# Thirteen permanent weight buffers, and the small operands that made room for them

### Which function is being tuned?

```python
def hybrid_mixer(x, w_in, b_gates, w_sc_conv, mh_gain, w_out):
    proj = jnp.einsum('bsd,dn->bsn', x, w_in)     # 3 x 1024 conv, 4 x 1024 mLSTM, 8 gates
    c_b, c_c, c_h, q, k, v, o, gates = jnp.split(proj, splits, axis=-1)
    y_conv = c_b * causal_dwconv(c_c * c_h, w_sc_conv)
    ...
    h = mlstm_chunkwise(q, k, v, i_pre, f_pre)     # 4 heads of 256
    h = head_layer_norm(h, mh_gain)
    h = jax.nn.sigmoid(o) * h
    y = jnp.concatenate([y_conv, y_mlstm], axis=-1)
    return jnp.einsum('bsd,de->bse', y, w_out)

def conv_ffn(x, w_up, w_ffn_conv, b_ffn_conv, w_down):
    hid = jnp.einsum('bsd,df->bsf', x, w_up)       # 2048 -> 11264
    hid = causal_dwconv(hid, w_ffn_conv, b_ffn_conv)
    val, gate = hid[..., :D_FF], hid[..., D_FF:]
    return jnp.einsum('bsf,fd->bsd', jax.nn.silu(gate) * val, w_down)

x = layer_norm(alpha * x + mixer(x), ln1_g, ln1_b)
x = layer_norm(alpha * x + ffn(x), ln2_g, ln2_b)
```

### What does the change do?

- Thirteen tile buffers are there from start to end instead of seven and the changing early ones, and four more from tile 73 on.
- The buffer `x_rows` is gone: the token rows are loaded into `z` itself, in two parts, on ScalarE's DMA queue, and the residual add works in place. `z`, `hn`, `hid_tok` and `z2` move to the region of `ext_raw` and `staged`.
- `ones` is a memset, `head_rows` a copy of the identity's first rows, so that the constants are 320 KB shorter.
- The rows of the second norm come from memory in their final form (1 MB, in four parts) after the last weight has been issued, instead of 32 KB that TensorE spreads and ScalarE copies.
- The last scores tile is half as long (0.5 MB): its other 64 tokens are taken from `ext_raw`, which is on the chip already. Its split is two operations on each engine in place of one.

```diff
-RAW, EARLY, LATE, LAST, SPLIT = 7, 4, 4, 2, 4
-SLOTS = RAW + EARLY + LATE + LAST
-EARLY_TO = (CC // 2 + 1, OUT // 2 + 6, V // 2 - 4, N_TILES)
-LATE_FROM, LAST_FROM = OUT // 2 + 5, OUT // 2 + 12
-FROM = [0] * RAW + [0] * EARLY + [LATE_FROM] * LATE + [LAST_FROM] * LAST
-TO = [N_TILES] * RAW + list(EARLY_TO) + [N_TILES] * (LATE + LAST)
+RAW, LATE, SPLIT = 13, 4, 4
+SLOTS = RAW + LATE
+LATE_FROM = OUT // 2 + 9
 SLOT = []
 for _n in range(N_TILES):
-    _free = [k for k in range(SLOTS) if FROM[k] <= _n < TO[k]]
+    _free = range(RAW if _n < LATE_FROM else SLOTS)
     SLOT.append(min(_free, key=lambda k: (max((m for m in range(_n) if SLOT[m] == k), default=-1), k)))
...
-        x_rows = at("x_rows", [TOK, D], RB)
-        z = at("z", [TOK, D], RB + 8192)
...
+        z = at("z", [TOK, D], RC + 12928)
...
@@ load (SyncE)
                 if n == LATE_FROM:
                     sp.wait_ge(half_done, CC)
-                if n == LAST_FROM:
-                    sp.wait_ge(half_done, OUT)
-                    sp.wait_ge(conv_turned, 6)
                 if BEFORE[n] is not None:
                     sp.wait_ge(half_lo, 2 * BEFORE[n] + 2)
...
+                elif n == S // 2 + 3:
+                    sp.dma_start(raw[SLOT[n]][:, 0:HW], tile(n)).then_inc(raw_in[SLOT[n]], 16)
                 else:
                     sp.dma_start(raw[SLOT[n]][:, :], tile(n)).then_inc(raw_in[SLOT[n]], 16)
...
-                if n == CC // 2 + 2:
-                    sp.wait_ge(half_lo, 2 * EARLY_LAST[0] + 2)
-                    sp.dma_start(x_rows[:, :], x_tok).then_inc(x_in, 16)
-                if n == OUT // 2 + 9:
-                    sp.wait_ge(y_turned, 2)
-                    sp.dma_start(ln2_in[:, :], ln2_small).then_inc(ln2_in_ready, 16)
                 load(n)
+            sp.wait_ge(half_done, UP_END[PAIRS - 1, 1] + 1)
+            for first, end in LN2_PARTS:
+                sp.dma_start(ln2_rows[first:end, :, :], ln2_rep[first:end, :, :]).then_inc(ln2_in, 16)
...
@@ GpSimd
+            pool.memset(ones[:, :], 1.0).then_inc(filled, 1)
...
@@ split (ScalarE; VectorE alike, with subtract)
+                if n == S // 2 + 3:
+                    hi = w_hi[s][:, :].rearrange("p (k t) -> p k t", k=8)
+                    early = raw[SLOT[n]][:, 512 * (i % 2):512 * (i % 2) + 512].rearrange("p (k t) -> p k t", k=8)
+                    act.activation(hi[:, :, 0:OWN], early, ACT.Copy)
+                    act.activation(hi[:, :, OWN:P], ext_raw[:, 8 * (i % 2):8 * (i % 2) + 8, 0:OWN], ACT.Copy).then_inc(half_hi, 1)
+                    return
...
-            def keep_ln2():
-                for j in range(4):
-                    act.wait_ge(ln2_spread, j + 1)
-                    act.activation(ln2_rows[:, j // 2, 512 * (j % 2):512 * (j % 2) + 512], ps[:, 2 + j % 2, :],
-                                   ACT.Copy).then_inc(ln2_kept, 1)
...
+            def load_x():
+                act.wait_ge(conv_turned, 6)
+                act.dma_start(z[0:OWN, :], x_tok[0:OWN, :]).then_inc(x_in, 16)
+                act.dma_start(z[OWN:TOK, :], x_tok[OWN:TOK, :]).then_inc(x_in, 16)
...
+                if i == CC + 13:
+                    load_x()
                 if i == UP + 2:
-                    keep_ln2()
                     ln1()
...
@@ add_z (VectorE)
-                dve.wait_ge(x_in, 16)
-                dve.scalar_tensor_tensor(z[:, cols], x_rows[:, cols], ALPHA, ps[0:TOK, n % 2, :], ALU.mult,
+                dve.wait_ge(x_in, 32)
+                dve.scalar_tensor_tensor(z[:, cols], z[:, cols], ALPHA, ps[0:TOK, n % 2, :], ALU.mult,
...
@@ VectorE, at half 7
+                    dve.tensor_copy(head_rows[:, :, :], ident[0:HEADS, 0:HEADS].unsqueeze(2).broadcast_to([HEADS, HEADS, P]))\
+                        .then_inc(heads_ready, 1)
...
@@ TensorE
-            def spread_ln2():
-                pe.wait_ge(ln2_in_ready, 16)
-                for j in range(4):
-                    if j >= 2:
-                        pe.wait_ge(ln2_kept, j - 1)
-                    pe.matmul(ps[:, 2 + j % 2, :], ln2_in[:, P * j:P * j + P], ln2_in[:, 512:1024], start=True,
-                              stop=True).then_inc(ln2_spread, 1)
...
                 if i == UP - 1:
-                    spread_ln2()
                     for b in range(4):
                         turn_x1(b)
```

More of the change, by code:

```diff
@@ L88 @@
 ALPHA_AT = UP + 4
-RAW, EARLY, LATE, LAST, SPLIT = 7, 4, 4, 2, 4
-SLOTS = RAW + EARLY + LATE + LAST
-EARLY_TO = (CC // 2 + 1, OUT // 2 + 6, V // 2 - 4, N_TILES)
-LATE_FROM, LAST_FROM = OUT // 2 + 5, OUT // 2 + 12
-FROM = [0] * RAW + [0] * EARLY + [LATE_FROM] * LATE + [LAST_FROM] * LAST
-TO = [N_TILES] * RAW + list(EARLY_TO) + [N_TILES] * (LATE + LAST)
+RAW, LATE, SPLIT = 13, 4, 4
+SLOTS = RAW + LATE
+LATE_FROM = OUT // 2 + 9
 SLOT = []
 for _n in range(N_TILES):
-    _free = [k for k in range(SLOTS) if FROM[k] <= _n < TO[k]]
+    _free = range(RAW if _n < LATE_FROM else SLOTS)
     SLOT.append(min(_free, key=lambda k: (max((m for m in range(_n) if SLOT[m] == k), default=-1), k)))
-EARLY_LAST = [max(m for m in range(EARLY_TO[e]) if SLOT[m] == RAW + e) for e in range(EARLY - 1)]
 USES = [SLOT[1:n + 1].count(SLOT[n]) for n in range(N_TILES)]
@@ L107 @@
 CONST, CONSTS = {}, 0
-for _name, _rows, _shape in (("ident", P, (P,)), ("order", EXT, (2, EXT)), ("tri", P, (P,)), ("ones", P, (P,)),
-                             ("causal", P, (TOK,)), ("head_rows", HEADS, (HEADS, P)), ("wg", P, (KD, 8)), ("bg", P, (8,)),
+for _name, _rows, _shape in (("ident", P, (P,)), ("order", EXT, (2, EXT)), ("tri", P, (P,)),
+                             ("causal", P, (TOK,)), ("wg", P, (KD, 8)), ("bg", P, (8,)),
                              ("valid", P, (WB,)), ("halo", P, (1,)), ("cw", P, (8, 3)), ("gain", P, (8,)),
@@ L116, with build @@
     CONSTS += -(-_size // 8) * 8
-WR = 16512
-RA = WR + (RAW - 2) * TW * 4 + SPLIT * 2 * HW * 4
+LN2_PARTS = ((0, 96), (96, 111), (111, 118), (118, P))
+SCRATCH = 64
+WR = SCRATCH + 128
+RA = WR + 7 * TW * 4 + SPLIT * 2 * HW * 4
 RT = RA + 34816
 RB = RT + 2 * TW * 4
-RC = RB + 32768
+RC = RB + 4 * TW * 4
 SBUF_END = 229368
-def build(nc, x_ext_t, x_tok, x_scores, x_sums, w_all, const_in, ln2_small, out):
+def build(nc, x_ext_t, x_tok, x_scores, x_early, x_sums, w_all, const_in, ln2_rep, out):
     ctx = ExitStack()
@@ L134, in sem @@
             return ctx.enter_context(nc.semaphore(name))
-        raw_at = [WR + 8192 * i for i in range(RAW - 2)] + [RT, RT + 8192]
-        raw_at += [RB + 8192 * i for i in range(EARLY)] + [RA + 8192 * i for i in range(LATE)]
-        raw_at += [RC + 8192 + 8192 * i for i in range(LAST)]
+        raw_at = [WR + 8192 * i for i in range(7)] + [RT + 8192 * i for i in range(6)]
+        raw_at += [RA + 8192 * i for i in range(LATE)]
         raw = [at(f"raw{i}", [P, TW], offset) for i, offset in enumerate(raw_at)]
-        w_hi = [at(f"w_hi{i}", [P, HW], WR + 8192 * (RAW - 2) + 8192 * i, F32R) for i in range(SPLIT)]
-        w_lo = [at(f"w_lo{i}", [P, HW], WR + 8192 * (RAW - 2) + 8192 * i + 4096, F32R) for i in range(SPLIT)]
+        w_hi = [at(f"w_hi{i}", [P, HW], WR + 8192 * (7 + i), F32R) for i in range(SPLIT)]
+        w_lo = [at(f"w_lo{i}", [P, HW], WR + 8192 * (7 + i) + 4096, F32R) for i in range(SPLIT)]
         qg_hi = at("qg_hi", [P, KD, HT + 8], RA, F32R)
@@ L162, in build @@
         p_lo = at("p_lo", [P, WB, HT], RC + 8704, F32R)
+        hn = at("hn", [TOK, W_ML], RC + 8704)
+        z = at("z", [TOK, D], RC + 12928)
+        hid_tok = [[at(f"hid_tok{i}{s}", [TOK, 512], RC + 12928 + 4096 * i + 2048 * s) for s in range(2)] for i in range(2)]
+        z2 = at("z2", [P, D // 2], RC + 12928 + 4096)
         h_t = at("h_t", [P, 4 * RING, 2, OWN], RC, F32R)
@@ L173, in build @@
         x1_lo = at("x1_lo", [P, KD, TOK], YT + 4224, F32R)
+        ln2_rows = at("ln2_rows", [P, 2, D // 2], YT)
         sig_o = at("sig_o", [TOK, W_ML], YT + 8448)
         ff = [[at(f"ff{i}{s}", [P, 4, OWN], YT + 8448 + 2048 * i + 1024 * s) for s in range(2)] for i in range(2)]
-        ln2_in = at("ln2_in", [8, 1024], YT + 8448)
         CO = YT + 12544
@@ L184, in const @@
             return columns.rearrange("p (a b) -> p a b", a=shape[0]) if len(shape) == 2 else columns
-        ident, order, tri, ones, causal, head_rows = (
-            const(n) for n in ("ident", "order", "tri", "ones", "causal", "head_rows"))
+        ident, order, tri, causal = (const(n) for n in ("ident", "order", "tri", "causal"))
         wg, bg, valid_c, halo_c, cw, gain_c, ln1_c, fc, eps = (
             const(n) for n in ("wg", "bg", "valid", "halo", "cw", "gain", "ln1_c", "fc", "eps"))
-        GA = CO + 4 * CONSTS
+        ones = at("ones", [P, P], CO + 4 * CONSTS)
+        head_rows = at("head_rows", [HEADS, HEADS, P], CO + 4 * CONSTS + 512)
+        GA = CO + 4 * CONSTS + 2560
         gate = at("gate", [P, WB, 8], GA)
@@ L222, in build @@
         ext_in, ext_h, ext_l = sem("ext_in"), sem("ext_h"), sem("ext_l")
```

(48 more changed lines are left out.)

### Where does the old version spend its time?

The page is one execution under the profiler, slowest core; times in us unless marked ns, Lnnn a source line. Parts: engine busy times, 40 slices in busy tenths (PEclk is TensorE's granted clock), DMA queues, the critical chain, the costliest instruction groups (busy, mean ns, idle before and its releaser), DMA issues.

```text
span 703.9 us, 8348 instructions; the slowest of 8 cores (695.1 to 703.9 us)
## 1 busy us (share of the span) xinstructions
PE 660.0 (94%) x3073; PEld 433.9 (62%) x3073; DVE 593.4 (84%) x782; ACT 529.0 (75%) x683; POOL 0.9 (0%) x7
## 2 busy tenths in 40 slices
PE   3899999999999999979999999999999989898983
PEld 2456688669869755545565756666666555455652
DVE  3678953987789999769899989999999887888998
ACT  3689855785677777687897879788888777777883
POOL 0000000000000000000000000000000000000000
PEclk9989999889989898878888988888888988989898
DMA  8999999998599999999999999999999999999970
GB/s 252 339 343 340 344 332 333 343 341 279 159 304 306 341 342 344 345 331 343 344 340 342 333 343 338 340 345 340 338 339 342 342 331 344 339 338 342 337 255 34
DMA packets 31525, 225.35 MB, mean 320 GB/s; under 512 B 3507, under 2 KB 3507, under 8 KB 4539
## 3 DMA queue, kind: packets, MB, share of 16 engines
q1 hardware_dynamic: 31485, 224.83, 94.6%
HBM read 224.29 MB, written 0.52 MB: 319 GB/s over the span
## 4 chain that ended last, share of the span: by engine, by line
PE 56%; DMA 24%; DVE 15%; ACT 3%; issue 1%; SPq 1%; ACTq 0%; DVEq 0%
PE ps L980 53%; DMA raw<-w_all 24%; DVE w_lo L563 10%; DVE ff L769 2%; ACT w_hi L323 2%; SPq L287 1%; PE ps L1006 1%; PE ps L1067 1%; DVE z_stat L792 0%; DVE z L790 0%; PE ps L1034 0%; PE ps L1059 0%; DVE least L623 0%; PE ps L1015 0%; DVE z L889 0%
## 5 line engine op out<-in xcount | busy, mean ns | idle before, releaser
L563 DVE TENSOR_TENSOR w_lo<-raw,w_hi 128x1024 fp32r<-128x1024 f32 x424 | 501.0, 1220 | 74.6 <-ACT w_hi L323 72.8
L323 ACT ACTIVATE w_hi<-raw 128x1024 fp32r<-128x1024 f32 x424 | 437.0, 1057 | 121.9 <-PE ps L980 78.1
L980 PE MATMUL ps<-w_hi,x_hi 128*66 128x512 f32 x352 | 149.6, 425 | 2.8 <-issue 2.0
L980 PE MATMUL ps<-w_hi,x_lo 128*66 128x512 f32 x352 | 148.7, 422 | 0.0
L980 PE MATMUL ps<-w_lo,x_hi 128*66 128x512 f32 x352 | 119.2, 423 | 2.9 <-DVE w_lo L563 2.9
L980 PE MATMUL ps<-w_hi,ext_hi 128*68 128x512 f32 x160 | 68.2, 426 | 12.5 <-ACT w_hi L323 12.5
L980 PEld LDWEIGHTS ps<-w_lo,x_hi 128*66 128x66 f32 x352 | 51.6, 150 | 43.0 <-DVE w_lo L563 9.0
L980 PEld LDWEIGHTS ps<-w_hi,x_hi 128*66 128x66 f32 x352 | 52.7, 150 | 39.1 <-issue 4.6
L980 PEld LDWEIGHTS ps<-w_hi,x_lo 128*66 128x66 f32 x352 | 52.9, 150 | 34.6 <-issue 1.2
L980 PE MATMUL ps<-w_hi,ext_lo 128*68 128x512 f32 x160 | 67.5, 422 | 0.0
L980 PE MATMUL ps<-w_lo,h_t 128*128 128x512 f32 x176 | 60.3, 426 | 5.5 <-DVE w_lo L563 4.9
(11 more groups left out here) (165 smaller groups left out, 550.7 us busy)
## 6 DMA issues: line engine op xcount, KB each, us to landing
raw<-w_all SPq DMA_DIRECT2D x202, 1024.0 KB, 27.7
raw<-x_scores SPq DMA_DIRECT2D x4, 1024.0 KB, 27.4
raw<-x_sums SPq DMA_DIRECT2D x4, 1024.0 KB, 16.6
raw<-w_all SPq DMA_DIRECT2D x4, 512.0 KB, 19.3
consts<-const_in SPq DMA_DIRECT2D x1, 840.0 KB, 13.4
ext_raw<-x_ext_t SPq DMA_DIRECT2D x1, 544.0 KB, 5.7
x_rows<-x_tok SPq DMA_DIRECT2D x1, 528.0 KB
out<-z SPq DMA_DIRECT2D x2, 256.0 KB, 2.0
```

What stands on the lines that cost most here:

```text
L323: act.activation(w_hi[s][:, :], raw[SLOT[n]][:, HW * (i % 2):HW * (i % 2) + HW], ACT.Copy).then_inc(half_hi, 1)
L563: dve.tensor_tensor(w_lo[s][:, :], raw[SLOT[n]][:, HW * (i % 2):HW * (i % 2) + HW], w_hi[s][:, :].bitcast(F32), ALU.subtract).then_inc(hal ...
L980: return pe.matmul(dst, left, right, start=start, stop=stop)
```

### What were the times without the change?

| | before |
|---|---|
| times of three runs, us | 695.97, 699.53, 717.12 |
| median, us | 699.53 |
| span of the profiled execution, slowest core, us | 703.9 |
| spans of the 8 cores in it, us | 695.1 to 703.9 |
| PE, DVE, ACT busy, share of span | 94%, 84%, 75% |
| weight loading queue, share of 16 engines | 94.6% |
| moved by DMA, mean rate | 225.35 MB, 320 GB/s |
| chain that ended last | PE 56%, DMA 24%, DVE 15%, ACT 3% |
| granted TensorE clock, median of die 0, of die 1 | 0.891, 0.860 |

### What was expected?

Loading and computing take turns as the bound. 12.3 us of loading plus 2.6 us bring the last tile about 15 us earlier; engines and loads allow 15 to 18, taken as 14.5: 685 us, range 678 to 695.

### What happened to the run time?

Change in run time: -1.0%.

| | before | after |
|---|---|---|
| median of ten runs, us | 699.67 | 691.63 |
| ratio of the times (95% interval) | | 0.990 (0.988 to 0.992) |
| span of the profiled execution, slowest core, us | 703.9 | 689.4 |
| spans of its 8 cores, us | 695.1 to 703.9 | 681.0 to 689.4 |
| granted TensorE clock, median of die 0, of die 1 | 0.891, 0.860 | 0.983, 0.981 |

A forecast was written before the change was run, and what follows sets the result against it.

The forecast's parts named there:

- the size of the pause: Weight loads, slices ten to thirteen: 16.1 us of loading lost while the loader waits for buffers; 12.3 us would come back.
- The price of four buffers: Where the loading loss is deepest: thirteen buffers are four more than before, worth 12.3 us of loading.
- 0.9 MB less to load, 2.6 us: Weight loading queue: 0.9 MB less is loaded ahead of the last weight, worth 2.6 us.
- The engines can use it: From 533 to 682 us: loads take 37.1 us a pair, VectorE and TensorE before that 33.3, so engines can follow.
- The limit of 15 us: Engines in the load-bound 148 us from 533 us on: that stretch could shrink by a tenth, 15 us.
- the 3.7 us of products taken off TensorE: Products that spread the second norm's rows: they leave the chain, 3.7 us.
- The norm rows are hidden: End of the kernel: the new 1 MB of norm rows follows the last weight, hidden behind the 20 us tail.
- The token rows behind the weights: Before the first residual add: rows might queue behind weight tiles, 27.7 us to land, stalling TensorE over 20 us once.
- The strongest way to the other side: Token rows on ScalarE's queue landing late before the first residual add: the time would be 705 us.

### Why was the prediction too high?

**What made the gain.** The thirteen buffers did, by ending a pause of the weight loads between 160 and 220 us, in which the loader waited for buffers that VectorE had yet to split. With the buffers given out as before and the rest of the change kept, the kernel took 1.0005 of the time before; with the whole change 0.990, and the load rate, which had fallen to 251 GB/s on core 2 of an execution of the kernel before, stays near 340. This step of the prediction was right.

**The step that failed is the size of the pause.** The prediction read 16.1 us of lost loading off the page and let 12.3 us of it come back, as four more buffers of a megabyte each. That page was taken in an execution whose granted TensorE clock was 0.86 to 0.89 on all cores. The kernel before, profiled a second time, had 0.97 to 0.98, as twelve of fourteen further executions beside that one had (0.97 to 0.99; the clocks of the ten times behind the 699.67 us aren't recorded), and lost 7.1 us on its slowest core and 7.5 us in the mean of the cores, against 13.3 us in the mean of the first; with the change 0.7 us is left. At the lower clock TensorE got less far where it is the chain (561 matmuls between 60 and 160 us, against 583), so buffers came free later; no run set the clock on purpose, and whether both executions were on one chip isn't recorded, so this link is read from two executions, not tried. The forecast took a loss from an execution at the lower clock off the median of others, 699.67 us, which is near the 700.55 us of the execution at the higher one. It let 12.3 us come back where 6.8 us did: 5.5 us too many, of the 7.5 us by which it was too high. The price of four buffers was also a misreading. Only from tile 61 on were there nine; at the bottom of the pause, between tiles 52 and 54 (15.0 us for two tiles in the first execution), there were ten, so three more, or 9.2 us.

**0.9 MB less to load, 2.6 us.** About right in size (the lead ahead of the pause was 3.2 to 3.8 us), but only together with the buffers. With the old buffers the tiles before the pause landed 3.2 us earlier and those after it 0.4 us: the pause grew from 7.5 to 10.1 us. With thirteen buffers tile 60 lands 10.2 us earlier, the pause and the bytes together.

**The engines can use it.** Right. The forecast was that VectorE and TensorE are faster than the loads in the FFN and can follow them if these come earlier. The engines took 31.7 us a pair of up-projection stages against the loads' 37, had caught up at 461 us, and from there on the chain is loads. In the second profile of the kernel before, the engines stand at the same point of the chain at 403.0 us, where they stand at 402.1 us with the change, but there the loads become the chain at 414.9 us: the change let the engines keep their own pace for some 47 us longer. The limit of 15 us that the forecast saw in them never came to bear, and the 33.3 us a pair that it was worked out from was also read at the low clock. For the same reason the 3.7 us of products taken off TensorE bought no time that can be seen: they are not in the chain any more, but the kernel with them gone and the old buffers was no faster than before.

**The norm rows are hidden.** This step failed in part: not from the loads, nearly from the time. The new megabyte of rows for the second norm was to be hidden behind the tail, but it is issued at 647.6 us, while the last tiles are under way, and the same 16 DMA engines move it. The last tile lands 11.1 to 11.6 us after tile 208 with the change, and 7.7 us after it when the rows are held back until it has landed: the rows delay it by some 3.6 us, near the 3.1 us of a megabyte at 340 GB/s. So it came only 8.5 us earlier than in the second profile of the kernel before, where 15 us were forecast and tile 208 came 11.8 us earlier. The time hardly felt it, 0.985 with the rows held back against 0.984 with the change: from tile 208 to the end it was 22.4 us against 23.3 and 23.9. On the profiled core VectorE's splits then stand in the chain nearly as long.

**The token rows behind the weights.** The strongest way to the other side didn't happen. The forecast feared that the token rows, half a megabyte for the first residual add, would queue behind the weight tiles and stop TensorE for over 20 us. They landed 10.3 us after their issue on ScalarE's queue, while a weight tile took 32.0 us (median) from its own, and VectorE waited for them 2.8 us. The Trainium skill, "DMA: Bandwidth & Descriptors", section "Queues, rings and completion order", says that each DMA engine takes turns between the queues that have work for it; the trace agrees, with 10.3 against 32.0 us. With these rows loaded early instead, into a buffer that the weights then lacked, the wait was gone and the kernel no faster (0.9915).

**What stays open.** Pause and bytes make 9.4 us (7.5 - 0.7 + 2.6). From the second profile of before to the first of the change, tile 60 lands 10.2 us earlier, tile 208 11.8 us, and the cores end 10.8 us earlier in the mean; the times gained 7.0 us in one measurement and 11.1 us in another. No run tells what makes the difference between the two measurements, nor the lead that is won between tiles 60 and 208. Against the second the forecast was only 3.4 us too high, less than the 5.5 us of the pause, so other terms then gave more than it allowed.

### What carries over to other kernels?

Before a pause in a profile is taken off the measured time, compare the granted clock of that execution with that of the timed runs; here the same pause was 13.3 us at 0.86 to 0.89 and 7.5 us at 0.97 to 0.98. Bytes saved ahead of a stretch in which the loader waits for buffers are given back in it; they count only once the buffers are there. And a long piece of the chain that is a transfer (10.3 us) is not a wait of that length (2.8 us): look at what the engine idled for.

### What did the hardware show?

The 16 DMA engines don't keep step. In the kernel before, profiled again, the first engine's part of tile 60 lands at 205.3 us and the last one's at 206.6 (means over the cores), after a pause, while it is 147.6 and 151.2 us at tile 44, before it; at tile 208 it is 663.1 and 673.3 us. With the change there is no pause, and it is 194.3 and 197.6 us at tile 60, but again 651.2 and 661.5 us at tile 208. So the lag of some 10 us at the end grows in the FFN's unbroken loads, with or without the pause ahead of them. The Trainium skill, "DMA: Bandwidth & Descriptors", section "Why a DMA increments its semaphore by 16 and not by 1", says that the engines of one transfer finish independently and that only the full count means that all has landed; the trace agrees, and the price here is that tile 208 is whole only 10 us after its first part is there.
